# A streaming-encoder layer with mixture of experts: modulation units moved between steps, norm sums and a read in other slots, the last job's pairs combined in one PSUM sum

## The edit

Sixteen units of gate1 are now spread one to each of steps 0 to 15, none falls in steps 16 to 19, and steps 20 to 27 keep four each. GpSimd runs `columns(0)` behind `diagonal(4)` and not behind `diagonal(7)`. The second and third channel sum move from slots 76 and 80 to 77 and 82, and the read of the last quad moves one out unit later. ScalarE copies column block 4 and keeps block 7 of the read matrices ahead of the sine tables, and copies block 5 behind them. In the last job the 8 tiles of the output are combined from both pairs in PSUM behind the last down product (8 adds on VectorE), where the first pair's 8 tiles were combined between the down products and the second pair's behind them (16 adds).

```diff
--- before.py
+++ after.py
@@ -82,9 +82,9 @@
 
 def ada_in_step(g):
 
-    if g < 8:
-        return g % 2
-    return 1 if g < 20 else 4
+    if g < 16:
+        return 1
+    return 0 if g < 20 else 4
 
 
 ADA_FIRST = [sum(ada_in_step(x) for x in range(g)) for g in range(STEPS_B + 1)]
@@ -92,8 +92,8 @@
 
 
 DRIVE_AT = [1, 3, 9, 15, 37, 44, 50, 55]
-READ_AT = [8, 14, 20, 26, 49, 55, 60, 85]
-SUM_AT = [74, 76, 80]
+READ_AT = [8, 14, 20, 26, 49, 55, 60, 86]
+SUM_AT = [74, 77, 82]
 
 
 def side_jobs(slot):
@@ -920,9 +920,9 @@
                               skip_group_check=True)
                 return last
 
-            out_units([0, 1])
-            side(85)
-            out_units([2, 3])
+            out_units([0, 1, 2])
+            side(86)
+            out_units([3])
             channel_sum(3)
             out_units([4, 5, 6, 7])
             pe.wait_ge(ab_landed, 16)
@@ -1067,17 +1067,19 @@
 
             def combine_last(j, i):
 
-                pr, m = divmod(i, 8)
-                n, t = divmod(m, 2) if pr == 0 else (m % 4, m // 4)
+                t, n = divmod(i, 4)
                 if i == 0:
                     pe.wait_ge(scatter_ready, j + 1)
-                if pr == 0 and t == 0 or pr == 1 and t == 0:
-                    pe.wait_ge(down_stored, j * 8 + 4 * pr + n + 1)
+                if t == 0:
+                    pe.wait_ge(down_stored, j * 8 + 4 + n + 1)
                 if i >= 2:
                     pe.wait_ge(added, j * 8 + i - 1)
-                for x in range(2):
-                    mm(ps[64 * x:64 * x + 64, 6 + i % 2, :], wpickT[:, pr, t * P + 64 * x:t * P + 64 * x + 64],
-                       yexp[pr][:, n, :], start=True, stop=True, skip_group_check=True).then_inc(combined, 1)
+                for pr in range(2):
+                    for x in range(2):
+                        last = mm(ps[64 * x:64 * x + 64, 6 + i % 2, :], wpickT[:, pr, t * P + 64 * x:t * P + 64 * x + 64],
+                                  yexp[pr][:, n, :], start=(pr == 0), stop=(pr == 1), skip_group_check=True)
+                        if pr == 1:
+                            last.then_inc(combined, 1)
 
             def job(j):
 
@@ -1121,10 +1123,8 @@
                 down(j_last, i // 4, i % 4)
                 if i == 0:
                     turn_hidden(j_last, 1)
-                for m in {4: range(0, 3), 5: range(3, 6), 6: range(6, 8)}.get(i, ()):
-                    combine_last(j_last, m)
-            for m in range(8, 16):
-                combine_last(j_last, m)
+            for i in range(8):
+                combine_last(j_last, i)
 
 
         @block.scalar
@@ -1235,20 +1235,20 @@
             column_copy(3)
             for r in range(4, 7):
                 keep_read(r)
+            column_copy(4)
+            keep_read(7)
             act.wait_ge(phase_ready, 1)
             A(sinT, cosT, ACT.Sin, scale=TWO_PI_DOWN).then_inc(table_sin, 1)
             A(rot128[:, 1, :], rot128[:, 0, :], ACT.Sin, scale=TWO_PI_DOWN).then_inc(table_sin, 1)
-            column_copy(4)
-            keep_read(7)
             act.wait_ge(table_sin, 2)
             A(cosT, cosT, ACT.Abs).then_inc(table_abs, 1)
             A(rot128[:, 0, :], rot128[:, 0, :], ACT.Abs).then_inc(table_abs, 1)
-            column_copy(5)
             act.wait_ge(table_abs, 2)
             A(cosT, cosT, ACT.Sin, scale=-TWO_PI_DOWN, bias=halfpi[:, :]).then_inc(tables_ready, 1)
             A(rot128[:, 0, :], rot128[:, 0, :], ACT.Sin, scale=-TWO_PI_DOWN, bias=halfpi[:, :]).then_inc(tables_ready, 1)
             act.wait_ge(wr_staged, 2)
             nc.scalar.copy(wr, wr_early).then_inc(wr_ready, 1)
+            column_copy(5)
             column_copy(6)
             for dst, src in (
                 (rbias[:, 0:NG], a["router_group_b"].to_broadcast([P, NG])),
@@ -1427,7 +1427,7 @@
 
             for i in range(8):
                 t, n = divmod(i, 4)
-                act.wait_ge(added, j_last * 8 + 8 + i + 1)
+                act.wait_ge(added, j_last * 8 + i + 1)
                 if i:
                     act.wait_ge(fin_sq, i)
                 A(junk, acc[:, t, n * N:(n + 1) * N], ACT.Square, accum_out=ss[:, t * 4 + n:t * 4 + n + 1]).then_inc(fin_sq, 1)
@@ -1499,13 +1499,13 @@
                 diagonal(q)
             z_tiles(1)
             diagonal(4)
+            columns(0)
             diagonal(5)
             diagonal(6)
             z_tiles(0)
             diagonal(7)
             pool.wait_ge(z_ready, 2)
             gp_.memset(mean_w, 1.0 / CH).then_inc(sum_consts, 1)
-            columns(0)
             columns(1)
             columns(2)
 
@@ -2033,16 +2033,13 @@
                                            ALU.mult).then_inc(fin_out, 1)
 
             store_down(j_last, 0)
-            for i in range(8):
-                add(j_last, i, i // 2, i % 2, 6 + i % 2)
-            dve.wait_ge(added, j_last * 8 + 8)
             store_down(j_last, 1)
             for i in range(8):
-                add(j_last, 8 + i, i % 4, i // 4, 6 + i % 2)
+                add(j_last, i, i % 4, i // 4, 6 + i % 2)
                 if i == 5:
                     final_var(0)
             dve.wait_ge(gain_landed, 16)
-            dve.wait_ge(added, j_last * 8 + 16)
+            dve.wait_ge(added, j_last * 8 + 8)
             final_rows(0)
             final_var(1)
             final_rows(1)
```

## The computation

```python
mod = silu(c) @ W_ada + b_ada            # 6 parts of 2048: shift1, scale1, gate1, shift2, scale2, gate2
h = rms_norm(x, norm1_g) * (1 + scale1) + shift1
p = h @ W_in                             # 256 tokens, 2048 -> 4096 columns
y_conv = silu(layer_norm(causal_conv31(p_val * sigmoid(p_gate)) + conv_b))
y_ssm = gelu(S5_scan(p_u) + d * p_u) * sigmoid(p_out_gate)
x = x + gate1 * (concat(rms_norm(y_conv), rms_norm(y_ssm)) @ W_out)
h = rms_norm(x, norm2_g) * (1 + scale2) + shift2
# top-1 of 4 groups, then top-2 of its 8 experts, each 2048 -> 512 -> 2048
x = x + gate2 * sum_e w_e * (silu(h @ Wg[e]) * (h @ Wu[e])) @ Wd[e]
out = rms_norm(x, final_norm_g)
```

## The kernel as it stood

| | |
|---|---|
| time, median of 3 (range) | 1532.99 us (1531.12 to 1535.0) |
| the profiled execution: time, span | 1533.17 us, 1531.4 us |
| TensorE busy, whole span | 1426.3 us (93%) |
| DMA rate, from about slice 16 of 40 on | 408 to 422 GB/s, until the last slice |
| TensorE, VectorE, GpSimd busy of 30 us, 330 to 360 us | 29.86, 30.00, 30.00 |
| the same, 360 to 390 us | 18.54, 13.71, 14.26; granted clock 0.83 |
| the same, 450 to 480 us | 29.89, 18.39, 0.00; DMA share 0.66 |
| the same, 540 to 570 us | 20.18, 14.53, 9.08; DMA share 0.54 |
| one ada unit; one chunk unit; one out unit (TensorE, from the chain of waits) | 0.91 (four in 3.64); 7.1; 7.0 us (two in 13.97) |
| VectorE: sum over tiles L1760; product L1765, L1776, L1803; reciprocal; one tile of the conv norm L1782 (x8) | 3.65; 2.3; 1.75; 0.64 us |
| ScalarE: square of the tiles; sqrt of a sum | 1.76; 0.48 us |

### One profiled run, no edit

How to read it: one execution, slowest core, us unless ns; L and a number is a source line. 1 busy time by engine, 2 the same in 40 slices (tenths; PEclk the granted TensorE clock), 3 DMA queues, 4 the chain that set the end, 5 groups by cost and what they waited for, 6 DMA issues and landing times.

```text
span 1531.4 us, 18660 instructions
## 1 busy us (share of the span) xinstructions
PE 1426.3 (93%) x7328; PEld 660.2 (43%) x7328; DVE 554.0 (36%) x950; ACT 160.0 (10%) x254; POOL 158.9 (10%) x112
## 2 busy tenths in 40 slices
PE   4989999996999979999999999999999999999977
PEld 2557777664544433333333343343343343333322
DVE  4235999996667430121121121121111111111105
ACT  3140100000411221000000010000010010000001
POOL 1000057067100035000000000000000000000000
PEclk9799999998999989999999999999999999999989
DMA  9999567599979949999999999999999999999992
GB/s 316 384 386 398 178 220 251 189 349 356 386 283 350 363 193 365 408 421 421 421 422 422 422 422 422 422 422 422 422 422 422 422 422 422 422 421 422 422 420 116
DMA packets 111008, 565.45 MB, mean 369 GB/s; under 512 B 10632, under 2 KB 10816, under 8 KB 52656
## 3 DMA queue, kind: packets, MB, share of 16 engines
q1 hardware_dynamic: 108368, 560.02, 91.0%
q10 hardware_dynamic: 2592, 4.78, 0.9%
HBM read 562.62 MB, written 2.13 MB: 369 GB/s over the span
## 4 chain that ended last, share of the span: by engine, by line
PE 62%; DVE 13%; DMA 8%; issue 6%; PEld 3%; POOL 3%; PEldq 2%; ACT 1%; SPq 1%; DVEq 0%; ACTq 0%; POOLq 0%
PE ps L1009 23%; PE ps L1043 15%; PE ps L977 8%; PE ps L1063 6%; DMA ring<-in_exp_w_down 6%; DVE arena L1751 3%; POOL skip L1466 3%; DVE arena L1721 2%; PEld ps L890 2%; PE ps L586 2%; PE ps L801 2%; DMA ring<-in_w_ada 1%; PEldq L894 1%; DVE arena L1709 1%; DVE arena L1708 1%
## 5 line engine op out<-in xcount | busy, mean ns | idle before, releaser
L1009 PE MATMUL ps<-ring,arena 128*64 128x512 f32 x2008 | 450.7, 593 | 7.4 <-DMA ring<-in_exp_w_up 4.7
L1009 PEld LDWEIGHTS ps<-ring,arena 128*64 128x64 f32 x2008 | 151.8, 137 | 276.5 <-issue 272.9
L1043 PE MATMUL ps<-ring,arena 128*64 128x512 f32 x1024 | 244.1, 603 | 19.8 <-issue 10.4
L801 PE MATMUL ps<-arena,ring 128*128 128x256 f32 x896 | 201.5, 382 | 1.3 <-ACT arena L1285 0.8
L801 PEld LDWEIGHTS ps<-arena,ring 128*128 128x128 f32 x896 | 167.8, 190 | 43.5 <-issue 21.9
L1974 DVE TENSOR_TENSOR arena<-arena,ps 128x512 f32<-128x512 f32 x72 | 49.5, 688 | 277.7 <-PE ps L1063 262.9
L1043 PEld LDWEIGHTS ps<-ring,arena 128*64 128x64 f32 x1024 | 72.0, 138 | 161.3 <-issue 152.9
L977 PE MATMUL ps<-arena 128*64 128x256 f32 x1024 | 124.6, 388 | 6.4 <-issue 3.8
L1466 POOL TENSOR_SCALAR skip<-ident,vT 128x128 f32<-128x128 f32 x8 | 97.7, 12218 | 209.5 <-PE ps L851 207.1
L1948 DVE TENSOR_SCALAR arena<-ps,mod 128x256 f32<-128x256 f32 x64 | 34.8, 544 | 228.1 <-PE ps L977 228.1
L890 PE MATMUL ps<-ring,arena 128*128 128x512 f32 x256 | 111.4, 594 | 1.4 <-ACT arena L1285 1.3
(11 more groups left out here) (268 smaller groups left out, 746.3 us busy)
## 6 DMA issues: line engine op xcount, KB each, us to landing
ring<-in_exp_w_down SPq DMA_DIRECT2D x128, 1024.0 KB, 20.5
ring<-in_exp_w_gate SPq DMA_DIRECT2D x127, 1024.0 KB, 18.3
ring<-in_exp_w_up SPq DMA_DIRECT2D x124, 1024.0 KB, 17.0
ring<-in_w_ada SPq DMA_DIRECT2D x96, 1024.0 KB, 11.6
ring<-in_w_in SPq DMA_DIRECT2D x32, 1024.0 KB, 12.2
ring<-in_w_out SPq DMA_DIRECT2D x16, 1024.0 KB, 9.8
arena<-in_exp_w_up SPq DMA_DIRECT2D x4, 1024.0 KB, 11.1
arena<-in_x SPq DMA_DIRECT2D x2, 1024.0 KB, 7.1
```

The costliest lines, as they stand in the source:

```text
L801: last = mm(ps[:, j // 2, (j % 2) * T:(j % 2 + 1) * T], ring[:, s, kk * N + j * P:kk * N + (j + 1) * P], hT[:, k, :], start=(k == 0 and j ...
L1009: last = mm(ps[64 * x:64 * x + 64, stage, :], xT[:, k, slot:slot + SLOTS], unit[:, kk * N:(kk + 1) * N], start=(k == 0), stop=(k == KD - 1 ...
L1043: last = mm(ps[half, 2 + n, :], hidT[pr][:, u, half], job_unit(m + x, False)[:, n * N:(n + 1) * N], start=(u == 0), stop=(u == 3), skip_gr ...
```

## Timing with the edit

New time over old: 0.9971, so close to no change.

The changed kernel takes 1527.99 us (median of 20 runs, 1524.67 to 1531.36) against 1531.6 us before (20 runs, 1530.95 to 1535.0). The ratio is 0.9971, with a 95% interval of 0.9964 to 0.9977: a gain of 4.4 us, 0.29%; the two medians lie 3.6 us apart. The profiled execution took 1530.55 us against 1533.17 us, so it shows 2.6 us of it. First the page of the changed kernel: span, busy times, and TensorE, granted clock and GB/s in 40 slices.

A forecast was written before the change was run, and what follows sets the result against it. TensorE was taken to set the pace up to the router, except where it waits, and expert-weight DMA behind it. Stages B and C minus 10.4 us, end minus 1.5: minus 11.9, 1521.1 us; stated 1521.5, range 1517 to 1527.

The forecast's parts named there:

- stage A was taken as unchanged: Ahead of stage B: no term was given; TensorE was said to set the pace except where it waits.
- The wait at the third part of the modulation: TensorE at 360 us, first unit of the third part: wait falls away, minus 11.5 us, low clock behind it minus 1.6.
- The slower ending that was feared: Among the quads: diagonal 5 runs into the second convolution, some 15 us more, about 1538 us; slower by over 0.3%: 0.02.
- Stage B: From the wait at 360 us to the first out unit: forecast 12.0 us shorter, over the wait, clock and sums.
- the conv norm: Ahead of the first out unit: square root, reciprocal and eight tiles take 7.4 us against about 5, plus 2.5.
- VectorE's chain: At the first sum: its input, ready on VectorE at about 371.3 us, is met almost exactly, plus 0.5 us.
- the later third sum: Ahead of the out units: moving this sum later saves a wait of 0.7 us.
- Stage C: Out units up to the router: forecast 1.6 us longer, at the fourth sum.
- The wait at the fourth sum: Behind the last read: one out unit of 7.0 us covers an input that takes about 8.6, plus 1.6 us.
- The end: Last job: same matmul work, cheaper combination of tiles, first half's square root no longer last; together minus 1.5 us.
- The jobs carry the shift: Behind the router: expert weights stream at full DMA rate, so time won in stages B and C shifts the whole stream.

## Review

### Why the prediction was wrong

It was forecast that the time falls to 1521.5 us, with 1517 to 1527 as range; it fell to 1527.99 us. The direction and the main mechanism were right, the size was not: 4.4 us by the ratio, where some 11 were forecast.

**The step that failed: stage A was taken as unchanged.** The sum had terms for stages B and C and for the end and none for ScalarE's new order, though the diff shows it. Its argument, that TensorE sets the pace "except where it waits", was never asked of stage A, where it does wait for ScalarE. In the changed kernel ScalarE copies column block 5 behind three table operations of 3.6 to 3.7 us each, TensorE idles 10.2 us for it, where two waits of 5.4 and 0.8 us stood before, and stage B starts 5.7 us later: 4.3 us more of waits and 1.9 more of matmuls at the low clock, less 0.5 by which that execution was ahead. 1.7 us of the slow matmuls are the last product of stage A, which ran slow in some runs with ScalarE's old order too. **This is the main cause of the small gain.** With ScalarE's old order put back and all else as changed, the kernel took 1522.86 us against 1532.62 before, a ratio of 0.994 (0.9923 to 0.9956), some 9 us of the 11.5 forecast; the new order alone on the kernel before made it slower, 1538.81 us, a ratio of 1.0033. With only the copy of block 5 put back between the operations the wait fell to 5.6 us and the kernel took 1523.86 us, a ratio of 0.995. The DMA share was 1.05 in each of them, yet none of TensorE's waits there was for a transfer: the time followed ScalarE's order.

The Trainium skill, in "TensorE: Matmul & The Clock Gate", section "What's actually happening", gives an idle array 1.2 GHz and a busy one 2.4 GHz. The trace agrees: the granted clock is 0.50 at 95 to 105 us, with TensorE idle up to 102.12 us, and 0.67, on its way back, in the 5 us behind.

**The wait at the third part of the modulation: right.** It was said that 11.5 us of TensorE at 360 us hang on one diagonal on GpSimd, which lasts 46 us beside VectorE's convolution, and on the column step queued behind it. In the changed kernel that step ends at 277.5 us, and the wait is gone. With the spread and the earlier column step alone the kernel took 1524.06 us, a ratio of 0.9947. The diagonal that starts beside a convolution still lasts 47.30 us, the ones beside the quads 0.60 to 1.64. The slower ending that was feared, a diagonal of the quads run into the second convolution, did not come: that diagonal took 0.60 us at 289.25, 37 us ahead of it. The Trainium skill, in "SBUF — State Buffer", section "SBUF: two separate sides", says that VectorE and GpSimd share a port pair, held for a whole instruction, and that a VectorE instruction with two SBUF inputs locks it against a GpSimd one that reads SBUF. The long diagonals fit that: the convolution's instructions take both inputs from SBUF, one runs directly behind the other, and the diagonal ends 0.5 us behind the last of them. No run here took the convolution away.

**Stage B: forecast 12.0 us shorter, measured 11.1.** Several terms were mis-sized, and they partly cancel. First, the first out unit waits 2.28 us for the conv norm, forecast as 2.5 us more; but it already waited 1.27 us for ScalarE before, so only 1.0 came on top. Second, VectorE's chain was put at 0.5 us, at the first sum. With a unit of gate1 in step 0 VectorE's first quad begins 5.9 us after the start of stage B and not 4.9, and the second convolution ends 241.5 us after it, where it was 239.25. TensorE waits 1.1 us at the first sum for it, and 2.8 us at the reads of the quads, where it was 0.6; nothing was set down for the reads. Third, the later third sum saves 0.3 us of TensorE's idle time, where 0.7 was forecast.

**Stage C: forecast 1.6 us longer, measured 3.4.** The wait at the fourth sum is there and of the forecast size, 1.5 us. The rest is a second visit of the low clock, not foreseen: behind the 2.28 us wait the first three out units took 22.47 us, with a granted clock of 0.66 over their first 5 us. Of three more runs with the same slots and the same wait, one took 22.43 us and two took 20.84, at 1.00. With the sums and the read put back in their old slots stage C had its old length, 139.76 us, for 1.0 us more in stage B; in time, 1526.24 us and a ratio of 0.9965 (0.9951 to 0.998), that isn't told from the changed kernel's 0.9971.

**The end: forecast 1.5 us shorter, measured 0.9.** From the last down product to the end of the span it took 24.23 us and not 18.14, for 7.0 us of combination moved there. And the down products, which now follow each other directly, catch up with their weights: the last 16 matmuls of them waited 1.56 us for a transfer, where before the combinations had filled that time. Over the jobs and the end together 0.6 us was won. The new end was not run alone, so its share of the time is read from the trace and not shown by a run.

**The jobs carry the shift, as forecast.** From the first gather to the end it took 970.0 us and not 970.6, so what was won or lost up to the router reached the end.

### What to carry to other kernels

Price every hunk of a diff, those too that seem to be housekeeping: an in-order engine that is 10% busy can still hold the busiest one, and a short copy that others wait for does not belong behind a row of long operations. Ask of each moved copy who waits for it and when its input is ready, and add to an idle stretch the slow clock behind it. When a wait of 11.5 us is taken out, look for what comes next within a few microseconds of it; here VectorE's chain ended almost together with TensorE's and took back some 3 us, in waits at the reads and at the first sum.

### What was not expected of the hardware

TensorE's low clock made equal programs differ. The last product of stage A took 8.83 us in the changed kernel and 7.15 us in the run with ScalarE's old order, and 8.83 us again in the run that also moved gate1's units, with the same stage A and the same waits of 0.75 and 0.86 us ahead of that product. The 20 runs of the changed kernel spread over 6.7 us, the 20 of the kernel before over 4.1. The mean granted clock of a run goes with its time in part: the three fastest of the changed kernel (1524.67 to 1525.24 us) had 0.981 to 0.982 and the slowest (1531.36) 0.977, but one of 1525.45 us had 0.977 too. So these visits are likely a share of the spread; that they are all of it isn't shown.
